# First RMS norm of a hybrid decoder layer: activations fetched by columns, inverse root mean square applied behind the products

## What was changed

The host hands over x a second time, by columns and in the order of seven chunks of tokens (`XCH`, up to 384 wide). A chunk is loaded as columns, multiplied by the gain alone on VectorE or ScalarE, and written to `XT` without the norm. Beside that ScalarE squares the chunk, VectorE sums the squares over the eight blocks of channels, a product with a matrix of ones sums over the partitions and leaves the sum in every partition, and VectorE adds epsilon and takes the reciprocal. As c times h holds the factor twice and b once more behind it, the reciprocal (the square of the factor) is multiplied onto u on GpSimd; the factor of b, g, q, k and v is taken up in the residual, in Silu's scale, in the rotation tables and in the decays, each by row. For those the reciprocals go by small DMAs from one partition to one column per tile. Transposes, row scaling and the tiles' sums of the first norm are gone. `CONV` has other ranges of tokens, 28 items as before.

```diff
+XCH = [(64, 336), (336, 720), (720, 976), (976, 1360), (1360, 1744), (1744, 2128), (0, 64)]
+CONV = [(cc, c0, c1, off) for cc in range(4) for (c0, c1, off) in ((64, 336, 2), (336, 720, 274))]
+CONV += [(cc, c0, c1, 2) for (c0, c1) in XCH[2:5] for cc in range(4)]
+SCALE_DVE = {2: 6}
+SCALE_ACT = {3: (9, 10), 4: (12, 13), 5: (15, 16), 6: (18,)}
+SQUARES = {2: 7, 3: 11, 4: 14, 5: 17, 6: 18}
+SUMS = {2: 7, 3: 11, 4: 15, 5: 18, 6: 19}
+ONES = {0: 0, 1: 2, 2: 8, 3: 12, 4: 15, 5: 18, 6: 19}
+ROOTS = {1: 2, 2: 9, 3: 13, 4: 16, 5: 19, 6: 20}
...
 # SyncE: chunks instead of rows, and the reciprocals by rows
+            load_chunk(0, 0, 4, "d_xth")
+            load_chunk(0, 4, 8, "d_xt0")
+            load_chunk(1, 0, 8, "d_xt1")
+            w.wait_ge("d_cw2h", 16)
...
+            load_chunk(2, 0, 8, "d_xt0")
+            w.wait_ge("d_cw3h", 16)
...
 # GpSimd
+                    u = ubuf[:, cc, off:off + N]
+                    e.tensor_tensor(out=u, in0=u, in1=inverse(chunk_of(k)), op=ALU.mult).then_inc(S["pool_u"], 1)
...
 # TensorE
-                for kc in range(8):
-                    ins = e.transpose(out=pv[:, kc, :n], in_=xs[:n, t % 2, kc * 128:(kc + 1) * 128],
-                                      identity=ident[:n, :n])
+                e.matmul(PB[6 + c % 2][:, 0:n], lhsT=ones[:, :], rhs=SS[:, c % 2, 0:n], start=True,
+                         stop=True).then_inc(S["pe_ones"], 1)
...
 # ScalarE
+                return e.activation(out=sq[:, k0:k1, :], in_=staged(c)[:, k0:k1, :], func=AF.Square)
...
+                    ins = e.activation(out=XT[:, kc, c0:c1], in_=staged(c)[:, kc, :], func=AF.Copy, scale=g1[:, kc:kc + 1])
...
 # VectorE
+                    ins = e.tensor_scalar(out=XT[:, kc, c0:c1], in0=staged(c)[:, kc, :], scalar1=g1[:, kc:kc + 1],
+                                          scalar2=None, op0=ALU.mult)
...
+                e.tensor_reduce(out=SS[:, c % 2, 0:n], in_=squares_of(c).rearrange("p k n -> p n k"), axis=AX.X,
+                                op=ALU.add).then_inc(S["dve_ss"], 1)
...
+                e.tensor_scalar(out=inverse(c), in0=PB[6 + c % 2][:, 0:n], scalar1=D * EPS, scalar2=None,
+                                op0=ALU.add).then_inc(S["dve_re"], 1)
+                w.wait_ge("dve_re", c + 1)
+                e.reciprocal(out=inverse(c), in_=inverse(c)).then_inc(S["dve_ri"], 1)
...
+                e.scalar_tensor_tensor(out=xr, in0=PB[cb][p0:p0 + n, :], scalar=rr[p0:p0 + n, 2, t:t + 1], in1=xr,
+                                       op0=ALU.mult, op1=ALU.add).then_inc(S["dve_xa%d" % cb], 1)
```

More of the change, by code:

```diff
@@ L33 @@
 V_LATE = (2, 3, SIDX + 1)
[L35 to L40, removed]
+XCH = [(64, 336), (336, 720), (720, 976), (976, 1360), (1360, 1744), (1744, 2128), (0, 64)]
+NXCH = len(XCH)
+XSAMP = NXCH - 1
+CONV = [(cc, c0, c1, off) for cc in range(4) for (c0, c1, off) in ((64, 336, 2), (336, 720, 274))]
+CONV += [(cc, c0, c1, 2) for (c0, c1) in XCH[2:5] for cc in range(4)]
+CONV += [(cc, c0, c1, 2) for (cc, c0, c1) in ((0, 1744, 2128), (0, 0, 64), (1, 1744, 2128), (1, 0, 64),
+                                               (2, 0, 64), (2, 1744, 2128), (3, 0, 64), (3, 1744, 2128))]
 NCONV = len(CONV)
@@ L85, in mcol, with chunk_of, last_of, chunk_at @@
     return 0 if t == SAMPLE else 64 + 128 * (t - 1)
-def conv_rows(k):
-    return 18 if k in SAMP else max(t for t in range(17) if xcol(t) < CONV[k][2]) + 1
+def chunk_of(k):
+    return XCH.index((CONV[k][1], CONV[k][2]))
+def last_of(c):
+    return max(k for k in range(NCONV) if chunk_of(k) == c)
+def chunk_at(c):
+    return sum(8 * (c1 - c0) for (c0, c1) in XCH[:c])
+def chunk_tiles(c):
+    (c0, c1) = XCH[c]
+    return [t for t in range(1, 17) if c0 <= xcol(t) < c1]
+def row_dmas(c):
+    return 3 if c == XSAMP else len(chunk_tiles(c)) + (1 if c == 0 else 0)
+def rows_landed(c):
+    return 16 * sum(row_dmas(b) for b in range(c + 1))
 def kv_rows(i):
@@ L312, in build_nc @@
     S0r = R3.f32(2 * 512).rearrange("p (r n) -> p r n", r=2)
+    ones = R3.f32(128)
     R4 = Region("gu", 3 * 4096)
     GU = R4.bf(3 * 2048).rearrange("p (r k n) -> p r k n", r=3, k=8)
+    R4.back()
+    XF = [R4.f32(8 * 384), MIXT[:, 4:8, :].rearrange("p k n -> p (k n)").bitcast(F32)]
     R4.back()
@@ L377, in build_nc, with staged, chunk_landed, chunk_scaled @@
         block = st.enter_context(nc.Block())
-        def x_row(t):
-            return Xm[:rows(t), :] if t == 0 else X[:rows(t), t % 4, :]
         def x_loaded(w, L):
-            if L == 0:
-                w.wait_ge("d_xm", 16)
-            else:
-                w.wait_ge("d_x%d" % (L % 4), 16 * ((L - 1) // 4 + 1))
+            w.wait_ge("d_x%d" % (L % 4), 16 * ((L - L_RES) // 4 + 1))
+        def staged(c):
+            n = XCH[c][1] - XCH[c][0]
+            src = XFS if c == XSAMP else XF[c % 2]
+            return src[:, 0:8 * n].rearrange("p (k n) -> p k n", k=8)
+        def chunk_landed(w, c):
+            if c == XSAMP:
+                w.wait_ge("d_xts", 16)
+            else:
+                w.wait_ge("d_xt%d" % (c % 2), 16 * (c // 2 + 1))
+        def chunk_scaled(w, c):
+            if c <= 2:
+                w.wait_ge("dve_xt1", c + 2)
+            else:
+                w.wait_ge("act_xt1", c - 2)
+        def squares_of(c):
+            n = XCH[c][1] - XCH[c][0]
+            return SQ[:, 0:8 * n].rearrange("p (k n) -> p k n", k=8)
+        def inverse(c):
+            n = XCH[c][1] - XCH[c][0]
+            return ris[:, :] if c == XSAMP else ri[:, c % 2, 0:n]
         def x1_stored(w, j):
@@ L415, in store_x1, with load_chunk @@
                     S["o_x%d" % ((L_RES + j - 1) % 4)], 16)
[L417 to L436, removed]
+            def load_chunk(c, k0, k1, sem):
+                n = XCH[c][1] - XCH[c][0]
+                e.dma_start(out=staged(c)[:, k0:k1, :].rearrange("p k n -> p (k n)"),
+                            in_=xcT[:, chunk_at(c) + n * k0:chunk_at(c) + n * k1]).then_inc(S[sem], 16)
@@ new lines, in row_of, with rows_out @@
+            def row_of(c, a, n, out):
+                src = inverse(c)[0:1, a:a + n]
+                e.dma_start(out=out, in_=src).then_inc(S["d_rows"], 16)
+            def rows_out(c):
+                w.wait_ge("dve_ri", c + 1)
+                w.wait_ge("d_rows", rows_landed(c - 1))
+                if c == XSAMP:
+                    row_of(c, 0, 64, rr[0:64, 0, 0:1])
+                    row_of(c, 0, 64, rr[0:64, 0, 17:18])
+                    row_of(c, 0, 64, rr[64:128, 0, 17:18])
+                    return
+                c0 = XCH[c][0]
+                if c == 0:
+                    row_of(c, 0, 16, rr[64:80, 0, 0:1])
+                for t in chunk_tiles(c):
+                    row_of(c, xcol(t) - c0, 128, rr[:, 0, t:t + 1])
@@ L438, in sync_prog @@
+            w.wait_ge("act_xsq", 4)
+            load_chunk(5, 0, 8, "d_xt1")
+            for c in range(3, NXCH):
+                rows_out(c)
+            w.wait_ge("dve_ss", NXCH)
+            w.wait_ge("pe_ones", NXCH)
             for j in range(1, 5):
                 L = L_RES + j - 1
-                w.wait_ge("act_xs1", (L - 4) - NC_EARLY + 1)
                 load_x(L, x_rows(ORDER[j]), rows(ORDER[j]))
@@ new lines, in carry @@
+            def carry(k):
+                (cc, c0, c1, off) = CONV[k]
+                N = c1 - c0
+                if k not in CARRIED:
+                    return
+                w.wait_ge("dve_c2", k + 1)
+                w.wait_ge("pool_u", k + 1)
+                if k in SAMP:
+                    e.tensor_copy(out=cso[:, cc, 0:32].rearrange("p (s t) -> p s t", s=16),
+                                  in_=ext[:, cc, :, 4:6]).then_inc(S["pool_car"], 1)
+                elif c1 == 2128:
+                    e.tensor_copy(out=cso[:, cc, 32:34], in_=ubuf[:, cc, off + N - 2:off + N]).then_inc(S["pool_car"], 1)
+                else:
+                    e.tensor_copy(out=ubuf[:, cc, 0:2], in_=ubuf[:, cc, off + N - 2:off + N]).then_inc(S["pool_car"], 1)
@@ new lines, in row_stats @@
+            def row_stats(c):
+                w.wait_ge("d_rows", rows_landed(c))
+                w.wait_ge("d_cs", 16)
+                w.wait_ge("d_tabs", 16)
+                if c == 0:
+                    (t0, t1) = (1, 3)
+                elif c == XSAMP:
+                    (t0, t1) = (0, 1)
+                    e.tensor_tensor(out=rr[:, 1, 17:18], in0=rr[:, 0, 17:18], in1=neghalf[:, 0:1],
+                                    op=ALU.pow).then_inc(S["pool_ra"], 1)
+                    w.wait_ge("pool_ra", c + 1)
+                    e.tensor_tensor(out=rr[:, 2, 17:18], in0=rr[:, 1, 17:18], in1=rr[:, 0, 17:18], op=ALU.mult)
+                else:
+                    (t0, t1) = (chunk_tiles(c)[0], chunk_tiles(c)[-1] + 1)
+                n = 80 if c == XSAMP else 128
+                m = t1 - t0
+                a = c + 1 if c < XSAMP else c + 2
+                e.tensor_tensor(out=rr[:n, 1, t0:t1], in0=rr[:n, 0, t0:t1], in1=neghalf[:n, 0:m],
```

(114 more changed lines are left out.)

239 lines of the change are left out of this document (120 added, 119 removed).

## The program it belongs to

```python
def _rmsnorm(x, g):
    xf = x.astype(jnp.float32)
    y = xf * lax.rsqrt(jnp.mean(xf * xf, axis=-1, keepdims=True) + EPS)
    return (y * g.astype(jnp.float32)).astype(x.dtype)

# _layer, D_MODEL = 1024, 2128 tokens per core, CONV_DIM = RET_DIM = 512, D_FF = 2816
xn = _rmsnorm(x, norm1_g)
z = xn @ w_in
b_gate, c_gate, h, q, k, v, g = jnp.split(z, cuts, axis=-1)
u = c_gate * h
ext = jnp.concatenate([conv_buf, u], axis=1)
conv_out = b_gate * sum(w_conv[j] * ext[:, j:j + L] for j in range(3))
qh, kh = _rope(q, pos), _rope(k, pos) * (RET_HEAD_DIM ** -0.5)
o, S_new = _retention(qh, kh, v, ret_state, log_gamma)      # chunks of 128 tokens
ret_out = silu(g) * groupnorm(o) * ret_norm_g
x = x + concatenate([conv_out, ret_out]) @ w_out
xn = _rmsnorm(x, norm2_g)
x = x + (silu(xn @ w_gate) * (xn @ w_up)) @ w_down          # then a final _rmsnorm
```

## The kernel as it stood

| | |
|---|---|
| time, median of 3 runs | 823.82 us |
| profiled execution: its own time | 825.61 us |
| its span, slowest of 8 cores | 823.9 us (the others from 819.3) |
| PE busy | 792.4 us, 96% of the span |
| DVE busy | 368.8 us, 45% |
| ACT busy | 240.5 us, 29% |
| POOL busy | 194.8 us, 24% |
| first product of the convolution starts at | 15.2 us |
| in 50 to 80 us: PE, DVE, ACT, POOL busy of 30 us | 29.51, 24.73, 24.27, 10.46 us |

### Profiler output for the unedited kernel

One profiled execution on the slowest core, in us unless ns is written; L12 is line 12 of the kernel. 1 busy time (PEld: TensorE's weight loads), 2 busy tenths in 40 slices (PEclk: granted clock), 3 DMA queues, 4 the chain that ended last, 5 costly groups with the idle time before them and its releaser, 6 DMA issues.

```text
span 823.9 us, 13958 instructions; the slowest of 8 cores (819.3 to 823.9 us)
## 1 busy us (share of the span) xinstructions
PE 792.4 (96%) x5014; PEld 427.0 (52%) x5014; DVE 368.8 (45%) x587; ACT 240.5 (29%) x452; POOL 194.8 (24%) x239
## 2 busy tenths in 40 slices
PE   3899988999999999999999999999999999999996
PEld 2786444455555555555555555555555544444442
DVE  4687666787878878532222222222222222322222
ACT  3487221444454444521211111111111101111111
POOL 5014015788665455300010000100000000000000
PEclk9999998999999999999999999999999999999999
DMA  8875956265422222126425243432211022232311
GB/s 178 167 244 129 186 83 128 65 131 167 140 103 98 83 78 78 52 80 144 90 52 103 52 90 64 73 56 38 40 27 25 1 81 103 103 127 104 122 58 64
DMA packets 24339, 78.40 MB, mean 95 GB/s; under 512 B 2816, under 2 KB 4608, under 8 KB 23504
## 3 DMA queue, kind: packets, MB, share of 16 engines
q0 software_dynamic: 8400, 27.79, 19.7%
q1 hardware_dynamic: 15648, 49.58, 17.9%
q10 hardware_dynamic: 224, 0.15, 0.1%
HBM read 85.70 MB, written 19.60 MB: 128 GB/s over the span
## 4 chain that ended last, share of the span: by engine, by line
PE 87%; DMA 4%; DVE 3%; issue 2%; POOL 2%; ACT 1%; DVEq 0%; SPq 0%; POOLq 0%; ACTq 0%
PE pb L955 19%; PE pb L959 19%; PE pb L1000 18%; PE pb L718 13%; PE pb L830 6%; PE pb L709 5%; DMA sb_wd<-cwb 2%; DMA sb_X<-xp 2%; PE pb L860 1%; PE pb L701 1%; PE pb L820 1%; POOL sb_wd L532 1%; PE pb L1008 1%; DVE sb_ht L1265 1%; DVE sb_ht L1268 1%
## 5 line engine op out<-in xcount | busy, mean ns | idle before, releaser
L955 PE MATMUL pb<-sb_xt,sb_gu 128*128 128x422 bf16 (+1 forms) x880 | 175.5, 342 | 0.5 <-DVE sb_wd L1333 0.5
L1398 DVE TENSOR_TENSOR sb_ht<-pb,sb_sgate 128x422 bf16<-128x422 f32 (+1 forms) x110 | 65.9, 599 | 246.1 <-PE pb L959 246.1
L959 PE MATMUL pb<-sb_xt,sb_gu 128*128 128x422 bf16 (+1 forms) x880 | 175.5, 342 | 0.0
L1000 PE MATMUL pb<-sb_wd,sb_ht 128*128 128x512 bf16 x704 | 152.1, 379 | 0.0
L1132 ACT ACTIVATE sb_sgate<-pb 128x422 f32<-128x422 f32 (+1 forms) x110 | 57.6, 524 | 244.8 <-PE pb L955 244.7
L718 PE MATMUL pb<-sb_ht,sb_xt 128*128 128x512 bf16 (+1 forms) x528 | 122.8, 386 | 0.3 <-DVE sb_X L1326 0.2
L959 PEld LDWEIGHTS pb<-sb_xt,sb_gu 128*128 128x128 bf16 x880 | 85.4, 97 | 72.2
L955 PEld LDWEIGHTS pb<-sb_xt,sb_gu 128*128 128x128 bf16 x880 | 85.3, 97 | 72.1 <-issue 0.7
L1000 PEld LDWEIGHTS pb<-sb_wd,sb_ht 128*128 128x128 bf16 x704 | 68.9, 98 | 83.0
L709 PE MATMUL pb<-sb_xt,sb_wd 128*128 128x512 bf16 (+3 forms) x672 | 90.7, 294 | 2.2 <-DVE sb_xt L1183 2.2
L718 PEld LDWEIGHTS pb<-sb_ht,sb_xt 128*128 128x128 bf16 (+1 forms) x528 | 50.9, 100 | 56.3 <-issue 3.5
(11 more groups left out here) (123 smaller groups left out, 726.9 us busy)
## 6 DMA issues: line engine op xcount, KB each, us to landing
sb_X<-xp SPq DMA_DIRECT2D x32, 512.0 KB, 4.5
yp<-sb_X SPq DMA_DIRECT2D x32, 512.0 KB, 2.7
sb_gu<-gub POOLq DMA_DIRECT2D x22, 512.0 KB, 6.1
sb_X<-yp SPq DMA_DIRECT2D x16, 512.0 KB, 3.9
sb_wd<-wdb POOLq DMA_DIRECT2D x11, 512.0 KB, 8.1
sb_ht<-wretb POOLq DMA_DIRECT2D x4, 1024.0 KB, 22.8
sb_wd<-cwb POOLq DMA_DIRECT2D x12, 256.0 KB, 9.9
sb_wd<-srT SPq DMA_DIRECT2D x8, 256.0 KB, 3.0
```

Source lines behind the costliest of these rows:

```text
L955: ins = e.matmul(PB[bg][:, :c1 - c0], lhsT=GU[:, f % 3, kc, 0:128], rhs=XT[:, kc, c0:c1], start=(kc == 0), stop=(kc == 7))
L959: ins = e.matmul(PB[bu][:, :c1 - c0], lhsT=GU[:, f % 3, kc, 128:256], rhs=XT[:, kc, c0:c1], start=(kc == 0), stop=(kc == 7))
L1000: ins = e.matmul(PB[bk][:n, :], lhsT=HT[:, f, mcol(t):mcol(t) + n], rhs=WD[:, f, cb * 512:(cb + 1) * 512], start=(f == 0), stop=(f == NFF ...
L1398: e.tensor_tensor(out=HT[:, f, c0:c1], in0=PB[gu_banks(k)[1]][:, :c1 - c0], in1=sgate[:, k % 2, :c1 - c0], op=ALU.mult).then_inc(S["dve_ht ...
```

## On the chip

Change in run time: +9.8%.

The changed kernel takes 904.45 and 905.28 us against 823.7 us before: ratio 1.098, 95% interval 1.096 to 1.100, nearly 10% slower.

The account below looks back on a forecast made before the run. TensorE was taken to set the convolution's pace. Savings of 8.5 (transposes), 2 (first product) and 1.5 us (column waits), less 4 for products with ones, gave 8 us; with 1 us off for stalls, 816.8 us, range 808 to 828.

Parts of the forecast that it names:

- TensorE's own work: Convolution: transposes leave TensorE's path, 8 to 9 us less; seven float32 products with ones add 4 us.
- The first product 4 to 5 us earlier: Convolution start: chain shrinks to one multiplication, first product 4 to 5 us forward; weights still land singly, 2 us counted.
- VectorE gains about 10 us of work: VectorE gives up column copies, 19.6 us, and takes on sums, reciprocals and some scalings, estimated at 30 us.
- 1 us is taken off for stalls: Convolution: 1 us allowed for stalls where VectorE's new work and GpSimd's step collide with narrow items.
- The other side: Convolution: reciprocal and strided sums cost VectorE several plain passes, it lags TensorE every chunk; about 834 us.
- GpSimd's step of about 1 us in each item's chain: Convolution: each item's chain gets a GpSimd step of about 1 us, from 1265 ns for 512 columns.
- The gap of 4.0 us behind the convolution stays: Behind the convolution: the 4.0 us gap was to stay unchanged, as were retention and the FFN.

Follow-up runs that it names:

- the kernel with the old chain: Against the 834.0 us kernel (statistics left out, better places): no GpSimd multiplication of u, taps right behind c times h; 838.0 us, ratio 1.017.

## Looking back

### Why the prediction was wrong

The forecast was 816.8 us; it is 904.5. The main cause is that the sum of squares and the reciprocal were put on VectorE in line with the work that TensorE waits for: TensorE's next instruction waited for the sum 26.4 us in all and for the last step of an item, which itself stands behind sums and reciprocals, 18.6 us. With the sum cut to one block of eight and the reciprocal replaced by a multiplication the kernel took 866.0 us in place of 904.5, and with their places changed as well 834.0.

The spans add up as follows, for the slowest core and for core 3, which never held the granted clock of 0.81 (us more than the 823.9 us before; "up to the end of the convolution" counts from the start of the span). The clock's part is the busy time less the 100.1 us that the same matmuls took at clock 1.00, in the kernel of 834.0 us.

| | core 1 | core 3 |
|---|---|---|
| idle time of TensorE up to the end of the convolution (16.6 before) | 51.0 | 51.6 |
| slower clock there | 24.9 | 18.6 |
| TensorE's own work there (104.5 before, 100.1 after) | -4.4 | -4.4 |
| all behind the convolution (702.8 before) | 8.3 | -3.7 |
| span (903.7 and 886.0) | 79.8 | 62.1 |

The idle time, with the fall to half clock that goes with it, is thus some 62 us of the loss. The other 18 us go with a third level of the granted clock, 0.81, which six cores held and core 3 did not. What set it off was not shown.

Point by point:

- *TensorE's own work, 4.5 us less (8.5 for the transposes, less 4 for the products with ones).* Right: 4.4 us less, 2.4 of it ahead of the first product. The seven products with ones took 4.8 us at clock 1.00.
- *The first product 4 to 5 us earlier, 2 us of them kept.* Half right, and nothing came of it. The first columns stood in `XT` at 10.6 us, where the first product had waited for them until 15.2. But on core 1 it now started at 16.0 us (14.2 on core 3): the first weights were asked for at 1.56 us and landed 14.3 us later. The columns' loads (2.6 MB in three pieces) were on the way beside them; that they delayed the weights is likely and was not tested.
- *VectorE gains about 10 us of work, and 1 us is taken off for stalls.* This is the step that failed, and twice. The work was sized too small: it came out at 36 us more in the stage (110.1 against 73.8 us), as the sums took 5364 ns for 3072 elements per partition and the reciprocal 2553 ns for 384. That alone fills more than the 106 us that the stage had before, by 4 us. The larger part is the 1 us for stalls, where TensorE's idle time grew by 51. VectorE was busy for 62% of the stage, less than the 70% before, and with the statistics left out its work was 75.0 us, as before, and the stage still 136.9 us long. The failure lies in taking spare capacity for absence of waits. A chunk's sum stands ahead of a product with ones in TensorE's queue, this ahead of the reciprocal in VectorE's, and this ahead of the taps that free the bank of TensorE's next product: two engines with fixed orders, each idle for part of the time that the other works. With the sum's cost gone but its place kept, TensorE still waited 8.8 us for it. With nothing left out and squares and sums placed one or two items earlier, the kernel took 877.1 us.
- *The clock.* The forecast has no term for it. Each wait of 4 to 8 us was followed by 3 to 5 us at about half clock. On core 3 this cost 18.6 us beside 51.6 us of idle time. It does not go in proportion: with the sum over one block of eight the idle time of the stage fell to 36.4 us, and the busy time stayed at 117.6 us.
- *The other side, "the sums and reciprocals cost several times a plain pass: 834 us".* The cost of the two operations was named, and right in kind: the reciprocal of 384 columns took 2553 ns where an addition took 550. The outcome was priced at 17 us above the forecast, where the kernel came out 88 above it. The text speaks of VectorE falling behind, not of two engines that wait in turn.
- *GpSimd's step of about 1 us in each item's chain.* The size was right (1001 ns for 384 columns). Left out alone it brought 21 us in one execution, 4 to 17 us between cores without the 0.81. With the other waits gone, the kernel with the old chain was 4 us slower than the one with the new, but the sums came later in it too.
- *The gap of 4.0 us behind the convolution stays.* It became 2.4 us, and a new wait of 3.9 us came ahead of it, for the identity matrix, whose cast stood behind the last taps on VectorE.

What remains open is the last 10 us (834.0 us, with the statistics out and better places, against 823.8). The fastest core of that kernel lost 12 us of idle time in its convolution stage in waits of 0.4 to 2.0 us, and no run took these away one by one.

The Trainium skill, "VectorE: DVE Perf Modes", section "First, the fixed hardware budget", says that the reciprocal is an iterative divide with a repeat count of eight, and the section "The perf-mode tier table (the rule you actually need)" that `tensor_reduce` has no faster mode than 1x. The traces agree in kind: between 272 and 384 columns the reciprocal grows by 700 ns, 6.25 ns each, against 0.9 to 1.0 ns for the addition ahead of it (550 ns for 384, about 440 for 272). The sum grows by 1.73 ns per input element.

### What to carry to other kernels

A reduction moved off the matrix engine's path is not off the path if a matmul, or the release of its bank, is queued behind its result. For each new instruction ask on which engine it stands, what stands behind it there, and what that releases; the spare busy share does not answer this. Compute a statistic a whole item or more ahead of its first reader, look at what its own length then delays (here the taps that free a bank, 25.5 us of waits in place of 18.6), and count each gap of TensorE of several us with the slow matmuls that follow it.

### What the runs showed of the hardware

Beside the levels 1.00 and 0.50, the granted clock stood at a third value for long. On six of eight cores of the changed kernel it held 0.81 from about 122 us on, gaps aside, to 285 us, though TensorE had been fully busy since about 200; the two others were at 1.00. The same stretch on core 1 (span 903.7 us):

```profile
230.00:260.00 30.00, 30.00 (x197) 0.81 0.60 136
```

and on core 3 (span 886.0 us):

```profile
230.00:260.00 30.00, 30.00 (x232) 1.00 0.70 182
```

The spans of the changed kernel lie at 901.1 to 903.7 us for the six and at 886.0 and 889.2 us for the two, so it costs 12 to 18 us of the 80. With the statistics left out it was seen on one pair of cores (864.2 and 863.4 us; the others 849.8 to 854.5, so that between cores without it leaving them out brought 32 to 39 us). The profiled execution of the kernel before, with all eight cores on matmuls, showed no such stretch.

The Trainium skill, "TensorE: Matmul & The Clock Gate", section "Seeing it yourself", names a current limiter that takes a whole die to 13/16 of the clock once a third core of it runs dense matmuls. The level agrees (13/16 is 0.8125). Neither its reach nor its condition does: here two cores of a die met it beside two that did not, and all eight cores of the kernel before ran without it. What set it off was not shown.
